# Decode attention of a hybrid trunk step with queries and probabilities as stationary operands in four column strips

## The edit

Scores and values swap their operands. For the scores of 2048 tokens (there are now two such rounds, `K`), the queries are stationary: `qr_s`, 128 columns for the rotary part, and `qa_s`, 32 columns of which 8 are used, for the latent part; the turned cache moves, 512 columns at a time. The four latent matmuls of a round write four groups of 32 partitions of one bank, that is, they use four different strips of 32 array columns. For the values, the probabilities come out of the exponential with heads on partitions, so they are turned by two new pieces of four transposes (`("p", 0)`, `("p", 1)`), copied to `prt`, and stand as 32 stationary columns in the four strips; the cache rows move, 128 columns. The new token no longer goes through PE: its score is in `new_col`, and DVE adds its value from `crow`, which is now broadcast to all partitions. `totals` adds the four strips by a matmul with the matrix `pick`, and the denominators likewise.

With it, maxima, shift, exponential and sum become one reduction over 1024 columns, one transpose, one matmul, and one exponential over 1024 columns with bias and accumulation. In the setup stage 16 small matmuls go; POOL gates the first block before its last two splits of the weights; the broadcast of `crow` is issued behind the first block's loads. `gs` is loaded at the end, and DVE no longer waits for it at the start. `queries` on POOL copies the queries of a sequence into the zeroed 32-column tiles.

```diff
-            sp.dma_start(crow[:], o[5].rearrange("a b s k -> (a s) b k")).then_inc(crow_in, 16)
-
             sp.wait_ge(rden_out, 16)
             load_cols(sp, first_raw, first_gate, first_rec, slice(0, P), out_r_in0)
+            sp.wait_ge(out_done, 64)
+            sp.dma_start(crow[:].rearrange("p b k -> p (b k)"),
+                         o[5].rearrange("a b s k -> (a b s k)").partition_broadcast(P)).then_inc(crow_in, 16)
             sp.wait_ge(crow_in, 16)
 
         @block.gpsimd
...
-            for part in ms:
-                last = pool.memset(part[:].bitcast(F32), 0.0)
-            last.then_inc(zeroed, 1)
+            pool.memset(qa_s[:], 0.0)
+            pool.memset(qr_s[:], 0.0)
+            pool.memset(new_col[:], MASKED).then_inc(zeroed, 1)
...
-            pool.wait_ge(out_r_in0, 16 * LOADS)
-            pool.tensor_tensor(first_gate[:], first_gate[:], first_rec[:], ALU.mult).then_inc(gate_divided, 1)
-            pool.wait_ge(gate_divided, 1)
-            pool.tensor_tensor(first_raw[:, 0:NG, :], first_raw[:, 0:NG, :], first_gate[:], ALU.mult).then_inc(out_gated, 1)
+                if n == 2:
+                    pool.wait_ge(out_r_in0, 16 * LOADS)
+                    pool.tensor_tensor(first_gate[:], first_gate[:], first_rec[:], ALU.mult).then_inc(gate_divided, 1)
+                    pool.wait_ge(gate_divided, 1)
+                    pool.tensor_tensor(first_raw[:, 0:NG, :], first_raw[:, 0:NG, :], first_gate[:],
+                                       ALU.mult).then_inc(out_gated, 1)
 
...
             dve.wait_ge(setup_pe, 6)
-            dve.tensor_copy(new_row[:], ps_a[0:1, 0:DB * H].rearrange("p (b h) -> p b h", b=DB))
-            kept(dve.tensor_copy(new_col[:], ps_r[0:H, 0:DB]))
+            dve.tensor_reduce(pick[:], ident[:].rearrange("p (g c) -> p c g", g=GRP)[:, 0:H, :], AX.X, ALU.add)
+            kept(dve.tensor_copy(new_col[0:H, :], ps_r[0:H, 0:DB]))
...
             for n in range(DB):
-                pe.matmul(ps_a[0:1, n * H:(n + 1) * H], lat_c[:, QC, n:n + 1], qabs[:, n, :], start=True, stop=False)
-                pe.matmul(ps_a[0:1, n * H:(n + 1) * H], krt[:, n:n + 1], qr[0:ROPE, n, 0, :], start=False, stop=True)
                 pe.matmul(ps_r[0:H, n:n + 1], qabs[:, n, :], lat_c[:, QC, n:n + 1], start=True, stop=False)
                 last = pe.matmul(ps_r[0:H, n:n + 1], qr[0:ROPE, n, 0, :], krt[:, n:n + 1], start=False, stop=True)
             last.then_inc(setup_pe, 1)
...
-        at = dict(zip(names, range(stride * NI + 2, UNITS)))
+        items = {j: 1 + stride * j for j in range(CACHED)}
+        at = dict(score0=items[ROUNDS[0]], score1=1 + stride * CACHED)
+        names = ("tile_maxima", "turn_maxima", "head_maxima", "spread", "exp")
+        at.update(zip(names, range(at["score1"] + 1, UNITS)))
+        items[CACHED], items[CACHED + 1] = at["exp"] + 2, at["exp"] + 3
         if last:
-            at.update(values=19, new=27, divide=28, project=29, mix=30, turn_mixed=31)
-        return stride, at
+            at.update(values=at["exp"] + 4, total=25, divide=26, project=28, mix=29, turn_mixed=31)
+        return {u: j for j, u in items.items()}, at
+    VALUES, TOTAL, DIVIDE = 0, 9, 11
     with ExitStack() as ctx:
         sems = []
...
+        def piece_target(eng, s, j):
+
+            what, n = ITEMS[j]
+            if what == "p":
+                if exists(s - 1, DB):
+                    eng.wait_ge(pv_done, s)
+                return prt[:, n].rearrange("p k c -> p (k c)")
+            K = n if what == "r" else n // GRP
+            if K > 0 or exists(s - 1, DB):
+                eng.wait_ge(scored, NK * s + K)
+            return crt[:] if what == "r" else ckt[:, n % GRP, :]
         block = ctx.enter_context(nc.Block())
...
                 load_x(b, b)
-            sp.dma_start(gs[:], mod_d[0:DB, 2 * D:]).then_inc(gs_in, 16)
             peeled(sp, DB, body)
+            sp.wait_ge(lo_ready, NB)
+            sp.dma_start(gs, mod_d[0:DB, 2 * D:]).then_inc(gs_in, 16)
...
+            def exponentials(s):
+
+                act.wait_ge(spread_done, s + 1)
+                act.activation(bias[:], ps_m[:, P:P + 1], ACT.Copy, scale=SCALE).then_inc(bias_ready, 1)
+                act.wait_ge(bias_ready, s + 1)
+                if exists(s - 1, DB):
+                    act.wait_ge(total_ready, s)
+                    act.wait_ge(piece_kept[1], NI // 2 * s)
+                act.activation(pr[:], ps_s[:], ACT.Exp, scale=SCALE, bias=bias[:], accum_out=dsum[:, 0:1])
+                act.activation(dsum[:, 1:2], new_col[:, ds(s, 1)], ACT.Exp, scale=SCALE, bias=bias[:]).then_inc(exp_ready, 1)
...
+            def queries(s):
+
+                if s >= 2:
+                    pool.wait_ge(scored, NK * (s - 1))
+                pool.tensor_copy(qa_s[:, s % 2, 0:H], qabs[:, s, :])
+                pool.tensor_copy(qr_s[:, s % 2, :, 0:H], qr[:, s, :, :]).then_inc(queries_ready, 1)
+
...
+            def tile_maxima(s):
+                dve.wait_ge(scored, NK * s + NK)
+                dve.tensor_reduce(peak[:, 0:1], ps_s[:].rearrange("p a n -> p (a n)"), AX.X, ALU.max).then_inc(peak_ready, 1)
+                dve.wait_ge(peak_ready, 2 * s + 1)
+                dve.tensor_tensor(peak[:, 1:2], peak[:, 0:1], new_col[:, ds(s, 1)], ALU.max).then_inc(peak_ready, 1)
+
+            def head_maxima(s):
+
+                dve.wait_ge(peak_turned, s + 1)
+                dve.tensor_reduce(negm[:], ps_m[0:1, 0:P].rearrange("p (g c) -> p c g", g=GRP).unsqueeze(1).broadcast_to(
+                    [1, GRP, QTILE, GRP]), AX.X, ALU.max, negate=True).then_inc(negm_ready, 1)
+
+            def total(s):
+
                 dve.wait_ge(pv_done, s + 1)
-                dve.reciprocal(rec[:, e, :], ps_o[:, H:2 * H]).then_inc(rec_ready, 1)
+                dve.scalar_tensor_tensor(out=osum[:], in0=crow[:, ds(s, 1), :].squeeze(1), scalar=dsum[:, 1:2],
+                                         in1=ps_o[:, 0:KVL], op0=ALU.mult, op1=ALU.add)
+                dve.tensor_scalar(dpick[:], pick[:], dsum[:, 0:1], None, ALU.mult).then_inc(total_step, 1)
+                dve.wait_ge(total_step, s + 1)
+                dve.scalar_tensor_tensor(out=dpick[:], in0=pick[:], scalar=dsum[:, 1:2], in1=dpick[:],
+                                         op0=ALU.mult, op1=ALU.add).then_inc(total_ready, 1)
+
+            def divide(s):
...
             normalise(NB - 1, 1, P)
+            dve.wait_ge(gs_in, 16)
...
                 for k in range(GRP):
-
-                    rows = (ck[e][:, g * GRP + k, :] if what == "t" else
-                            cr[e][:, (g * QT // 2 + k) * GRP:(g * QT // 2 + k + 1) * GRP, :].rearrange("p g r -> p (g r)"))
+                    if what == "t":
+                        K, g = divmod(n, GRP)
+                        rows = ck[e][:, slot(K, g, k), :]
+                    elif what == "r":
+                        rows = cr[e][:, slot(n, 0, k):slot(n, 0, k + 1), :].rearrange("p g r -> p (g r)")
+                    else:
+                        rows = pr[:, n, k * P:(k + 1) * P]
                     last = pe.transpose(ps_c[:, j % 2, k * P:(k + 1) * P], rows, ident[:])
                 last.then_inc(piece_turned, 1)
...
+            def score(s, e, K):
+                for parity in range(2):
+                    pe.wait_ge(piece_kept[parity], NI // 2 * s + kept_before(ROUNDS[K], parity))
+                if K == 0 and exists(s - 1, DB):
+                    pe.wait_ge(exp_ready, s)
+                if K == 0:
+                    pe.wait_ge(queries_ready, s + 1)
+                pe.matmul(ps_s[:, K, :], qr_s[:, e].rearrange("p g c -> p (g c)"), crt[:], start=True, stop=False,
+                          skip_group_check=True)
+                for g in range(GRP):
+                    last = pe.matmul(ps_s[g * QTILE:(g + 1) * QTILE, K, :], qa_s[:, e, :], ckt[:, g, :],
+                                     start=False, stop=(g == GRP - 1), skip_group_check=True)
                 last.then_inc(scored, 1)
 
...
+            def turn_maxima(s):
+                pe.wait_ge(peak_ready, 2 * s + 2)
...
+                pe.transpose(ps_m[0:1, 0:P], peak[:, 1:2], ident[:]).then_inc(peak_turned, 1)
+
+            def spread(s):
+
+                pe.wait_ge(negm_ready, s + 1)
+                pe.matmul(ps_m[:, P:P + 1], negm[:].rearrange("p g c -> p (g c)"), ones[0:1, 0:1],
+                          start=True, stop=True).then_inc(spread_done, 1)
...
+            def values(s, e, j):
+
+                K, half = divmod(j, 2)
+                if j == 0:
+                    for parity in range(2):
+                        pe.wait_ge(piece_kept[parity], NI // 2 * (s + 1))
                     if exists(s - 1, DB):
-                        pe.wait_ge(olat_ready, s)
-                for k in range(g * GRP, (g + 1) * GRP):
-                    pe.matmul(ps_o[:, 0:H], ck[e][:, k, :], pr[e][:, k, :], start=(k == 0), stop=False)
-
-            def new_value(s, e):
-
```

(67 more changed lines are left out.)

168 lines of the change are left out of this document (61 added, 107 removed).

## The program it belongs to

```python
q_abs = jnp.einsum('bthd,khd->bthk', q_nope, w_uk)
s_past = jnp.einsum('bthk,bsk->bhts', q_abs, past_ckv) + jnp.einsum('bthr,bsr->bhts', q_rope, past_kr)
s_new = jnp.einsum('bthk,bsk->bhts', q_abs, ckv) + jnp.einsum('bthr,bsr->bhts', q_rope, kr)
sc = jnp.concatenate([s_past, s_new], axis=-1).astype(jnp.float32) * SM_SCALE
p = jax.nn.softmax(sc, axis=-1).astype(ckv.dtype)
o_lat = (jnp.einsum('bhts,bsk->bthk', p[..., :n_past], past_ckv)
         + jnp.einsum('bhts,bsk->bthk', p[..., n_past:], ckv))
y = x + gate[:, None, :] * jnp.einsum('bte,ed->btd', mixed, w_out)   # every prompt block and the 8 rows
```

## Baseline

| | us |
|---|---|
| median of 3 runs (range) | 1632.19 (1630.35 to 1653.55) |
| the profiled execution | 1633.24 |
| its span, first to last instruction | 1631.6 |
| PE busy in the span | 1498.3 (92%) |
| DVE, ACT, POOL busy | 758.2, 650.3, 532.5 |

### One profiled run, no edit

One profiled execution on the slowest core, in us unless ns is written; L12 is line 12 of the kernel. 1 busy time (PEld: TensorE's weight loads), 2 busy tenths in 40 slices (PEclk: granted clock), 3 DMA queues, 4 the chain that ended last, 5 costly groups with the idle time before them and its releaser, 6 DMA issues. The chain is left out here.

```text
span 1631.6 us, 24769 instructions
## 1 busy us (share of the span) xinstructions
PE 1498.3 (92%) x8776; PEld 1262.9 (77%) x8776; DVE 758.2 (46%) x1515; ACT 650.3 (40%) x1280; POOL 532.5 (33%) x439
## 2 busy tenths in 40 slices
PE   8787799999998689999999999999559999999997
PEld 1487699999998467777777777777337888888886
DVE  0588433223231676667676767662242233332233
ACT  0255322221110556566666666567511222221221
POOL 0355432322221524344343434333342222212210
PEclk9899899999999799999999999999768999979999
DMA  9233221111111100000000000000455443444410
GB/s 372 91 123 126 84 65 53 53 53 58 51 35 39 51 4 8 12 8 15 4 15 12 7 14 7 7 8 11 149 176 150 150 109 130 167 141 142 142 53 28
DMA packets 80553, 119.07 MB, mean 73 GB/s; under 512 B 17427, under 2 KB 63667, under 8 KB 78260
## 3 DMA queue, kind: packets, MB, share of 16 engines
q1 hardware_dynamic: 67838, 75.12, 15.8%
q0 software_dynamic: 3456, 27.26, 4.4%
q10 hardware_dynamic: 9168, 15.50, 2.7%
HBM read 95.21 MB, written 22.90 MB: 72 GB/s over the span
## 5 line engine op out<-in xcount | busy, mean ns | idle before, releaser
L1180 POOL TENSOR_TENSOR pt_lo<-pt,pt_hi 128x512 fp32r<-128x512 f32 (+2 forms) x160 | 171.2, 1070 | 256.3 <-ACT pt_hi L1085 256.0
L1084 ACT ACTIVATE pt<-att_ps_s 128x512 f32<-128x512 f32 (+1 forms) x320 | 170.2, 532 | 144.3 <-PE att_ps_s L1339 79.4
L1240 DVE TENSOR_REDUCE mx<-att_ps_p 128x1 f32<-128x512 f32 (+2 forms) x300 | 177.4, 607 | 96.2 <-PE att_ps_p L1309 76.1
L1085 ACT ACTIVATE pt_hi<-att_ps_s 128x512 fp32r<-128x512 f32 (+1 forms) x320 | 169.3, 529 | 0.0
L1251 DVE TENSOR_TENSOR pt_lo<-pt,pt_hi 128x512 fp32r<-128x512 f32 (+1 forms) x160 | 122.4, 765 | 95.1 <-ACT pt_hi L1085 93.8
L107 PE MATMUL mix_ps_u<-mix_h_hi,wb_hi 128*128 128x256 f32 x512 | 146.4, 286 | 0.0
L109 PE MATMUL mix_ps_u<-mix_h_hi,wb_lo 128*128 128x256 f32 x512 | 145.1, 283 | 0.0
L108 PE MATMUL mix_ps_u<-mix_h_lo,wb_hi 128*128 128x256 f32 x512 | 145.0, 283 | 0.0
L107 PE MATMUL att_ps_o<-pt_hi,v_hi 128*128 128x512 f32 (+1 forms) x320 | 126.9, 397 | 9.7 <-DVE pt_lo L1251 8.5
L107 PE MATMUL out_ps_y<-wo_hi,mixed_hi 128*128 128x512 f32 x256 | 123.0, 481 | 11.8 <-POOL mixed_lo L1934 11.8
L1337 PE MATMUL att_ps_s<-q_hi,k_hi 97*128 97x512 f32 (+1 forms) x320 | 118.8, 371 | 1.6 <-issue 1.6
(11 more groups left out here) (343 smaller groups left out, 3455.4 us busy)
## 6 DMA issues: line engine op xcount, KB each, us to landing
ada<-in_ada_w_dram SPq DMA_DIRECT2D x8, 1536.0 KB, 16.3
lat_x<-in_x_prompt_dram SPq DMA_DIRECT2D x16, 512.0 KB, 4.2
mix_x<-in_x_prompt_dram SPq DMA_DIRECT2D x16, 512.0 KB, 3.6
x_rows<-in_x_prompt_dram SPq DMA_DIRECT2D x16, 512.0 KB
out_dram<-y ACTq DMA_DIRECT2D x16, 512.0 KB, 6.9
lat_wraw<-in_w_in_dram POOLq DMA_DIRECT2D x8, 768.0 KB
gate_att_scratch<-gate_a SPq DMA_DIRECT2D x16, 256.0 KB, 2.3
pool_scratch<-mixed SPq DMA_DIRECT2D x32, 128.0 KB, 2.1
```

What stands on the lines that cost most here:

```text
L1084: act.activation(pt[:, k % 2, 0:n], ps_s[:, k % 2, 0:n], ACT.Exp, scale=SCALE)
L1085: act.activation(ph[0][:, k % 4, 0:n], ps_s[:, k % 2, 0:n], ACT.Exp, scale=SCALE).then_inc(exp_done, 1)
L1180: pool.tensor_tensor(ph[1][:, k % 4, 0:n], pt[:, k % 2, 0:n], ph[0][:, k % 4, 0:n].bitcast(F32), ALU.subtract).then_inc(p_lo_ready[1], 1)
L1240: dve.tensor_reduce(mx[:, I % 2, r, c:c + 1], chunk_bank(g, n)[:, 0:width], AX.X, ALU.max).then_inc(chunk_read, 1)
```

## Forecast, written ahead of the run

PE, busy for 92% of the span and always from 1264 us, bounds the kernel. 1633.2 - 15 (eight sequences) - 7.5 (start and setup) - 19 (clock) = 1592 us; its own range 1575 to 1614, the whole range 1545 to 1645.

## Timing with the edit

Run time went down by 4.9%.

| | before | after |
|---|---|---|
| median in the same comparison (4 runs each) | 1642.58 us | 1561.61 us |
| range | 1630.35 to 1653.55 | 1559.36 to 1564.00 |
| profiled execution, its span | 1633.2, 1631.6 | 1564.0, 1562.3 |

The changed kernel takes 0.951 of the time before (95% interval 0.942 to 0.960). The forecast was 1592 us, the rival with full overlap 1553; the step on which the forecast rested, half overlap, did not hold.

The account below looks back on a forecast made before the run.

Parts of the forecast that it names:

- the rival with full overlap: Scores and values on PE: four strips cost what one does; 1553 us, chance 0.23.
- half overlap: Scores and values on PE: a strip's second record runs beside the next strip's first; -1.7 us each per sequence.
- the bound of full overlap: Upper bound for strips on PE: four cost what one costs; scores -4.3 us, values -3.9 us a sequence.
- the 3.2 that the forecast estimated for four strips: Speed factor for four column strips, estimated from the skill's 2.38 for three; it gave 1560 us.
- The waits: Two new PE waits in each sequence's softmax chain, together +1.4 us, bounds 0 to 3.
- the exponential: PE's first turn of the probabilities: ACT needs 2.9 us with 2.1 us of cover, so PE waits 0.8.
- the peak: PE's turn of the maxima: DVE needs about 2.0 us with 1.4 us of cover, so PE waits 0.6.
- the totals: PE's sum of the strips: DVE's `total`, with three units of cover, was costed at nothing.
- The clock: Half-clock stretches of PE in steady sequences: three quarters of their 25 us go, -19 us, bounds 0 and -25.
- the three calls: PE's new-token matmuls, removed by the change: -1.05 us a sequence; the clock fell soon after them, cause not shown.
- The start: Output stage's start: DVE's first copy waits for an earlier transfer, shortening PE's 5.9 us gap; -6 us, bounds -2 and -11.
- Setup: Setup stage's end: POOL's gating steps move into an earlier gap; -1.5 us, bounds -2 and +2.

Follow-up runs that it names:

- the subtraction elsewhere: Changed kernel with ScalarE's copy to the next block's high half, and GpSimd's subtraction waiting for it, issued at a block's second unit instead of ninth: 1553.4 us.
- the wider chain: Changed kernel with more units between the softmax chain's steps, for example the peak turned 5 units behind the scores instead of 2: 1535.6 us.
- scores in one strip: Changed kernel with all four latent score matmuls of a round written to column strip 0: 1590.0 us.
- the kernel before without the one-row calls: Kernel before without the two new-token matmuls whose stationary lies on one partition; the call with the ones remains: 1597.3 us.

## Review

### Why the prediction was right in its direction and wrong in its step

**The strips.** The failing step is the one said to be "an argument from the order of starts, not a row": that the first record of the next strip "starts no earlier" than the second record of the strip before. With it four latent matmuls were forecast at 2.2 us and a value piece at 1.0; both came out near the bound of full overlap: 0.99, where that bound is 0.9, and 0.57, where it is 0.45. The starts show it directly: the first four records of a round start within 0.02 us in four strips, and in one strip only one has started 0.34 us behind the first. No row of before had two matmuls in different strips, and the order of starts there was the order of use of one resource; I took it for a property of the list. By the experiments the strips are worth 3.6 times for the scores (3.56 / 0.99) and 3.3 for the values (1.86 / 0.57). The Trainium skill, TensorEngine Tiling (Array Packing), Key Properties, says that different tiles can execute weight loads and matmuls in parallel; the rows agree, with these factors. Both are above the 3.2 that the forecast estimated for four strips, and the in-order start that it named beside it does not hold among strips by these starts; the measurement decides. That the measured time lies inside the forecast's range, 1545 to 1645 us, is no support for half overlap: the range was drawn to take in most of the full overlap too, the rival that held.

**The waits.** Forecast 0.8 us for the exponential, measured 0.76 to 0.84. Forecast 0.6 us for the peak, measured 1.58 to 1.82 in six sequences; the totals were costed at nothing, with the cover of three units, and took 6.0 us. The chain itself was not too short: the reduction took 1.22 us where 1.21 was costed, and without GpSimd beside the maximum the wait for the peak is gone from the list. What was missed is GpSimd. The price of 0.625 us for the small maximum was a mean over eight from 149 to 864 ns, and that spread would have said that a step of 0.15 us is held up by something.

**The clock.** Forecast -19 us, measured 27.3 - 6.8 = 20.5 less from the second sequence on. The stretches that the forecast read as 8 us long, up to a unit's start at 1396.89 us, last 6.8 by PEclk; its price did not rest on that. That the clock fell for the three calls, which the forecast called not shown, is shown by the run without two of them; that the last sequence has the same calls and no fall stays unexplained. The three half-clock stretches that the changed kernel has there stand at PE's waits of 1.80, 1.81 and 2.50 us. Not every such wait brings one: others of 1.81 and 1.82 us did not, nor did two of 1.58. In the three kernels without the wait for the peak (the subtraction elsewhere, the wider chain, scores in one strip) the steady sequences have none, though the first of them has six waits of 1.33 to 1.39 us.

**The start.** Forecast -6 us: the gap is 2.7 us shorter and the clock loss of the stretch behind it 3.4 smaller, 6.1. The agreement is partly luck: most of the idle time was to go, and less than half of it did, and the kernel before without the one-row calls has the shorter stretch too, behind a gap of 5.3 us.

**Setup.** Forecast -1.5, measured -0.2 (PE's first projection at 1213.20 us after 1213.36). In the eight kernels of this record with the new setup that projection lies between 1210.44 and 1214.37 us, so one pair does not decide this term. The earlier gap of GpSimd is there, but its gating now lies beside VectorE's small steps: two products of 8x512, 0.67 and 0.68 us before, take 1.72 and 2.72, and GpSimd's two splits 7.99. I did not test this place by itself, so the cause is not shown; the durations are of the pattern that the moved subtraction settled.

**The sum.** Full overlap by the forecast's own terms is -54 us with 1.4 us of waits a sequence; with 21.1 / 8 = 2.6 it is -44. With -6 for the start, 0 for setup and -20.5 for the clock: 1633.2 - 70.5 = 1563 us, against 1564.0 in the profile.

### What to carry to other kernels

Before a cost is bounded by the order of records, ask which resource makes that order; the records here that shared no columns of the array did not share it. Read the spread of a group, not its mean: the small VectorE step here with a median ten times its minimum was standing behind GpSimd. And a gain by the total can hide a wait that came with it: most of the waits that this change brought went away when work was moved between units, and with the gap at the start that was worth another 31 us.

### What the runs showed that was not expected

- Four float32 matmuls with 32 stationary columns in four strips take 0.99 us together, one with 128 columns 0.96; the order among the strips changes a piece of eight by 0.02 us.
- A 128x1 maximum on VectorE takes 0.16 us, and 1.92 while GpSimd subtracts 128x1024; GpSimd's own instruction, which started first, takes 2.34 us there and 2.34 to 2.40 in the whole run.
- Two short matmuls with a stationary on one partition, 0.6 us a sequence, cost the kernel before another 27 us by the clock that fell behind them.
